# Another order of work at the two joints between projection and projection on TensorE, VectorE and ScalarE

**Profile.** The page is one execution under the profiler, slowest core; times in us unless marked ns, Lnnn a source line. Parts: engine busy times, 40 slices in busy tenths (PEclk is TensorE's granted clock), DMA queues, the critical chain, the costliest instruction groups (busy, mean ns, idle before and its releaser), DMA issues.

```text
span 2083.4 us, 28990 instructions
## 1 busy us (share of the span) xinstructions
PE 1943.6 (93%) x12014; PEld 1873.1 (90%) x12014; DVE 951.1 (46%) x1608; ACT 521.9 (25%) x1126; POOL 440.7 (21%) x211
## 2 busy tenths in 40 slices
PE   7899989998898897998989899999999999999996
PEld 7898979997687797997889789999999999999995
DVE  7852176675765428414352662332332332332245
ACT  6222212225653324202332441001001001001023
POOL 0000011131000134220023223333234143143130
PEclk9999999999988898998989999999999999999998
DMA  5143222122104311114311121111111011011032
GB/s 192 60 139 103 86 96 82 62 82 84 31 11 167 112 41 41 39 38 175 135 51 51 51 81 45 57 41 39 43 41 51 31 44 52 28 51 51 21 112 91
DMA packets 61949, 146.21 MB, mean 70 GB/s; under 512 B 4352, under 2 KB 34432, under 8 KB 60288
## 3 DMA queue, kind: packets, MB, share of 16 engines
q1 hardware_dynamic: 33952, 103.53, 14.7%
q10 hardware_dynamic: 27872, 40.88, 5.7%
HBM read 120.95 MB, written 23.44 MB: 69 GB/s over the span
## 4 chain that ended last, share of the span: by engine, by line
PE 80%; DVE 12%; issue 4%; ACT 4%; DMA 1%; ACTq 0%; SPq 0%; DVEq 0%
PE bank L199 22%; PE bank L202 22%; PE bank L203 22%; PE bank L1090 2%; PE bank L1101 1%; DVE acc L1789 1%; DVE NL L280 1%; PE bank L1060 1%; PE bank L915 1%; PE bank L967 1%; DVE hid_l L2285 1%; PE bank L737 1%; PE bank L266 1%; PE bank L796 1%; PE bank L906 1%
## 5 line engine op out<-in xcount | busy, mean ns | idle before, releaser
L202 PE MATMUL bank<-NL,w_hi 128*128 128x384 f32 x1800 | 610.1, 339 | 0.0
L199 PE MATMUL bank<-NH,w_hi 128*128 128x384 f32 x1608 | 549.1, 341 | 12.5 <-DVE NL L339 6.6
L203 PE MATMUL bank<-NH,w_lo 128*128 128x384 f32 x1608 | 544.3, 339 | 0.0
L579 POOL TENSOR_TENSOR w_hi<-w_raw,one 128x1024 fp32r<-128x1024 f32 x90 | 178.3, 1981 | 1113.7 <-PE bank L199 987.6
L202 PEld LDWEIGHTS bank<-NL,w_hi 128*128 128x128 f32 x1800 | 341.6, 190 | 2.4 <-issue 1.2
L199 PEld LDWEIGHTS bank<-NH,w_hi 128*128 128x128 f32 x1608 | 305.2, 190 | 15.3 <-DVE NL L339 6.7
L203 PEld LDWEIGHTS bank<-NH,w_lo 128*128 128x128 f32 x1608 | 304.7, 190 | 0.0
L581 POOL TENSOR_TENSOR w_lo<-w_raw,w_hi 128x1024 fp32r<-128x1024 f32 x90 | 235.6, 2618 | 7.1
L2268 DVE TENSOR_TENSOR ACC<-ACC,bank 128x384 f32<-128x384 f32 x240 | 132.0, 553 | 124.1 <-PE bank L203 124.0
L199 PE MATMUL bank<-hid_h,w_hi 128*128 128x384 f32 x528 | 181.4, 343 | 4.7 <-DVE ACC L2268 4.7
L203 PE MATMUL bank<-hid_h,w_lo 128*128 128x384 f32 x528 | 177.7, 337 | 0.0
(11 more groups left out here) (345 smaller groups left out, 2990.7 us busy)
## 6 DMA issues: line engine op xcount, KB each, us to landing
w_raw<-in_wall SPq DMA_DIRECT2D x130, 512.0 KB, 3.3
cK<-in_cmk SPq DMA_DIRECT2D x8, 1024.0 KB, 7.0
cV<-in_cmv SPq DMA_DIRECT2D x8, 1024.0 KB, 5.0
H<-in_xT SPq DMA_DIRECT2D x5, 1536.0 KB, 12.3
scratch_h<-H ACTq DMA_DIRECT2D x3, 1536.0 KB, 6.1
Hback<-scratch_h ACTq DMA_DIRECT2D x3, 1536.0 KB, 12.0
out_y<-Hback ACTq DMA_DIRECT2D x6, 768.0 KB, 3.6
Kb<-in_kc SPq DMA_DIRECT2D x6, 512.0 KB, 9.4
```

Of the source, the lines that this page charges most:

```text
L199: m = mm(out, ah, bh, start=(i == 0), stop=False)
L202: mm(out, ah, bl, start=False, stop=False)
L203: m = mm(out, al, bh, start=False, stop=(i == n - 1))
L579: pool.tensor_tensor(whi[s][:], raw[s % 2][:], bc(one[:, 0:1], [P, WI]), ALU.mult).then_inc(w_hi, 1)
```

**Old kernel.**

| | before |
|---|---|
| median of three runs | 2078.83 us (2076.47 to 2082.36) |
| the profiled execution | 2085.23 us, span 2083.4 us |
| TensorE busy | 1943.6 us, 93% |
| VectorE, ScalarE, GpSimd busy | 951.1, 521.9, 440.7 us |
| granted TensorE clock, mean | 0.959 |
| chain that ended last | TensorE 80%, VectorE 12%, ScalarE 4% |
| joint 1, 806 to 822 us: TensorE busy in four slices of 4 us | 3.08, 0.00, 0.00, 3.58 us |
| the same slices: granted clock | 1.00, 0.71, 0.50, 0.51 |
| GpSimd busy, 802 to 806 and 806 to 810 us | 3.92 and 3.92 us of 4 |
| joint 1, `post(1)` on VectorE | 4.85 us (scale), then 5.45 us (residual) |
| joint 1, `post(2)` on VectorE | 3.35 us, then 3.42 us |
| joint 1, TensorE, first unit of `second` | starts 824.97 us, last matmul 828.99 us |

**Computes.**

```
mix = concat(y_ssd, y_att) @ w_out
h   = x + rms_norm(mix, g_post_mix)
qx  = rms_norm(h, g_pre_x) @ wq_x          # joint 1: w_out, two norms, wq_x
ox  = cross_attention(qx, mem_k, mem_v)
h   = h + rms_norm(ox @ wo_x, g_post_x)
hn  = rms_norm(h, g_pre_ffn)               # joint 2: wo_x, two norms, w_gate / w_up
f   = (silu(hn @ w_gate) * (hn @ w_up)) @ w_down
h   = h + rms_norm(f, g_post_ffn)
```

**Modification.** TensorE takes the sums of the new residual's squares later in its list: `x_sum` of chunk 0 after unit 23 instead of after unit 22 of the first projection, those of chunks 1 and 2 after units 3 and 7 of the second instead of 1 and 5. VectorE takes `low` of chunk 0 after the add of unit 19 instead of 18, `low` of chunk 1 after that of unit 23 instead of 22, the second add of chunk 0's squares after `post(1)` instead of ahead of it, and the adds of chunk 1 after `post(2)` instead of ahead of it. ScalarE takes the second half of chunk 0's squares behind `post_std` of chunk 1 (still ahead of unit 21), those of chunk 1 behind the high parts of chunk 2, and at joint 2 the first gate's Silu ahead of the scale of chunk 1. The first four units of `fourth` get a wait for the banks that they write. The argument `base` isn't used.

```diff
--- before.py
+++ after.py
@@ -1024,15 +1024,14 @@
                         post_pe(pe, z0)
                     if q == 20:
                         post_pe(pe, z0 + 1)
-                    if q == 22:
-                        x_sum(pe, p0)
+                x_sum(pe, p0)
                 for q in range(n_second):
                     second(q)
                     if q == 0:
                         post_pe(pe, z0 + 2)
-                    if q == 1:
+                    if q == 3:
                         x_sum(pe, p0 + 1)
-                    if q == 5:
+                    if q == 7:
                         x_sum(pe, p0 + 2)
 
             joined_pe(first, second, 0, P_X, 24)
@@ -1145,6 +1144,8 @@
             def fourth(q):
                 if q % 4 == 0:
                     pe.wait_ge(n_lo, SPLIT_FF + 2 * (q // 4 + 1))
+                if q < 4:
+                    pe.wait_ge(lin_ev, 24 * 3 + q + 1)
                 up_unit(q, 0, 0, I_FF + 1)
 
             joined_pe(third, fourth, 3, P_FF, 12)
@@ -1565,7 +1566,7 @@
                 for i in range(i0, i1):
                     x_square(act, p, i)
 
-            def joined_act(first, z0, p0, gain, keep=None):
+            def joined_act(first, z0, p0, gain, base, keep=None):
                 for q in range(24):
                     first(q)
                     if q == 16:
@@ -1573,25 +1574,26 @@
                     if q == 18:
                         rows(p0, z0, gain)
                         squares(p0, 0, 2)
-                    if q == 19:
-                        squares(p0, 2, 4)
                     if q == 20:
                         post_std(act, z0 + 1)
+                        squares(p0, 2, 4)
                     if q == 22:
                         rows(p0 + 1, z0 + 1, gain)
-                        squares(p0 + 1, 0, 2)
-                        x_std(act, p0)
                     if keep and q in (18, 22):
                         keep(q // 4 - 4)
-                squares(p0 + 1, 2, 4)
+                x_std(act, p0)
+                squares(p0 + 1, 0, 2)
                 post_std(act, z0 + 2)
-                x_std(act, p0 + 1)
                 rows(p0 + 2, z0 + 2, gain)
                 if keep:
                     keep(2)
+                squares(p0 + 1, 2, 4)
+                if keep:
+                    gate(0)
+                x_std(act, p0 + 1)
                 squares(p0 + 2, 0, 2)
 
-            joined_act(lambda q: lin_post(act, 0, 0, q, g("MIX"), G_POSTMIX), 0, P_X, G_PREX)
+            joined_act(lambda q: lin_post(act, 0, 0, q, g("MIX"), G_POSTMIX), 0, P_X, G_PREX, I_WQ)
             squares(P_X + 2, 2, 4)
             x_std(act, P_X + 2)
 
@@ -1673,8 +1675,7 @@
                     act.wait_ge(f_dn, 24 * (gi - 1))
                 act_f(g(f"hid_h{gi % 2}{f}")[:, cs(c)], g(f"hr{n % 2}")[:], ACT.Copy).then_inc(f_hh, 1)
 
-            joined_act(lambda q: lin_post(act, 2, 1, q, g("QX"), G_POSTX), 3, P_FF, G_PREF, keep)
-            gate(0)
+            joined_act(lambda q: lin_post(act, 2, 1, q, g("QX"), G_POSTX), 3, P_FF, G_PREF, I_FF, keep)
             gate(1)
             squares(P_FF + 2, 2, 4)
             hid_high(0)
@@ -2153,21 +2154,18 @@
                     post_add(dve, pair, q)
                     if q == 16:
                         post(0)
-                    if q == 18:
+                    if q == 19:
                         low(0)
-                    if q == 19:
                         x_add(dve, p0, 1)
-                        x_add(dve, p0, 2)
                     if q == 20:
                         post(1)
+                        x_add(dve, p0, 2)
                         x_add(dve, p0, 3)
-                    if q == 22:
-                        low(1)
-                x_add(dve, p0 + 1, 1)
-                x_add(dve, p0 + 1, 2)
-                x_add(dve, p0 + 1, 3)
+                low(1)
                 second(0)
                 post(2)
+                for i in (1, 2, 3):
+                    x_add(dve, p0 + 1, i)
                 second(1)
                 low(2)
                 second(2)
```

**After the run.** New time over old: 1.0057, so slower.

The changed kernel is slower. Over seven runs of each, the median went from 2082.03 to 2096.37 us; the ratio is 1.0057 with a 95% interval of 1.0038 to 1.0076, that is 11.9 us (7.9 to 15.8) on 2082 us. The two profiled executions took 2085.23 and 2093.31 us.

What follows compares the result with a forecast made beforehand. TensorE was taken to bound the kernel. Per joint, waits of 17 to 18 us and restarts of 4 to 5, against about 18 before, made 4 us longer, 8 for both: 2087 us, range 2076 to 2096.

Steps and rivals of the forecast that it cites:

- TensorE would reach chunk 0's sum at 813 us instead of 809, and the adds would be done at 826 instead of 818.3: At chunk 0's sum of squares: unit 23 fills the wait, VectorE's adds come later; the wait becomes 12 to 13 us.
- The cause named: On VectorE: chunk 0's low part waits for unit 19's square, then meets GpSimd's splitting; beside it eight instructions took 10.47 us.
- The wait of 3.56 us at the results' sum of chunk 2 would go: At chunk 2's results' sum: unit 23's square is added in time, so the 3.56 us wait and its restart go.
- slow restart: TensorE after a joint's wait: half clock, 0.52 us instead of 0.33 us per matmul; restarts 4 to 5 us per joint.
- A new wait of 4 to 6 us at chunk 1's sum: Chunk 1's adds come at about 850 us, TensorE by about 845: 4 to 6 us wait, 2 to 3 us restart.
- The sum, 4 us per joint: Per joint: waits 17 to 18 us and restarts 4 to 5, against about 18 before; 4 us longer, 8 for both.
- first wait: TensorE's wait at chunk 0's sum of squares: 9.34 us before, forecast at 12 to 13 us.
- ScalarE's extra table loads at joint 2 would stay hidden: On ScalarE at joint 2: the extra table loads should stay hidden; no size given.
- The strongest other way: GpSimd hardly holds VectorE, adds done by 818 us: both waits shrink, each joint gains 6 us, about 2066 us.

**Why the prediction was right, and where its sizes were off.**

The forecast was a kernel slower by 8 us (2087 us, from the 2078.83 us of before), since VectorE's first low part would run into GpSimd's weight splitting and chunk 1's adds would come too late. It is slower by 11.9 us (ratio 1.0057, 1.0038 to 1.0076). On the 2078.83 us from which the forecast started, the ratio gives 2090.7 us; the median of the seven runs as it stands, 2096.37 us, lies 0.4 us above the forecast's range, which ended at 2096.

**The main cause is the first low part on VectorE**, eight instructions that write the low-order part of chunk 0's new residual. Taken behind unit 19's add, it loses the 4 us in which VectorE was idle and meets GpSimd's weight splitting: 13.53 us instead of 4.32. With that one move undone, and all else changed, the kernel is back at the time of before (ratio 0.9995, 0.9979 to 1.0011). It is not the only cause: with chunk 1's squares and adds put back instead, the ratio is 1.0022 (1.0005 to 1.0039). Point by point:

- *TensorE would reach chunk 0's sum at 813 us instead of 809, and the adds would be done at 826 instead of 818.3.* Right: 812.7 and 826.1 us. The wait was put at 12 to 13 us and was 13.55, against 9.34 before.
- *The cause named: the low part starts late and runs into GpSimd's splits.* Right. With the splits of the second projection's first weights held back until chunk 0's adds were done, the low part took 4.32 us and the sum began 11 us sooner; with the low part put back, the sum began 5 us sooner. The third weight block, which unit 23 frees early, was not in the argument: the new places of the sums on TensorE alone, with the other engines in the old order, make the sum 3.9 us later and leave the time as it was (ratio 0.9997, 0.9979 to 1.0016). The sum slipped by 7.8 us; with the low part put back, and the third block still early, some 3 us of that remain.
- *The wait of 3.56 us at the results' sum of chunk 2 would go, as unit 23's square would be added in time.* The wait went: 0 and 0.20 us at the two joints. But the add is done no sooner, at 833.13 us instead of 832.82 at joint 1. TensorE comes later: its first unit of the next projection ends at about 833.2 us instead of 829.3, and the results' sum starts at 833.18 us instead of 832.88. What is saved is the slow restart behind that wait.
- *A new wait of 4 to 6 us at chunk 1's sum.* Right: 4.71 us at both joints. With chunk 1's squares and adds put back ahead of chunk 2's residual it is gone, and the ratio falls from 1.0057 to 1.0022; not to 1, and at joint 2 a wait of 3.19 us at chunk 2's sum takes its place.
- *The sum, 4 us per joint.* Undersized. The waits at the joints grew from 12.90 to 18.26 us and from 13.09 to 18.23 us, 10.5 us together. In the slow restarts matmuls start 0.32 us apart instead of 0.17 (granted clock 0.50 from 852 to 856 us after the change, 1.00 from 840 to 844), so they cost about half of their length, an estimate: before, they last 3.4 and 6.0 us at joint 1 and 3.9 and 3.3 us at joint 2; after, 3.8 and 6.0, 3.5 and 5.5 us. That is 8.3 us before and 9.4 after, 1.1 more, and 11.6 us in all, beside 11.9 measured. Missed were about 1 us of the first wait and the second joint before, whose restarts cost 3.6 us and not 5.
- *ScalarE's extra table loads at joint 2 would stay hidden.* No wait of TensorE for them shows: behind the joint it waits 1.2 us in all up to 1410 us, for the adds of the down projection.
- *The strongest other way: adds done by 818 us, 6 us gained per joint.* The adds were done at 826.1 us. In the run with the splits held back the sum began at about 815 us, and the waits at the joint were still 17 us instead of 18.3: the splits came later and took chunk 1's low part from 4.31 to 14.02 us, and chunk 1's sum was then waited for by 10.87 us. So adds that are done early are not by themselves worth 6 us, as the splits then meet other work of VectorE. What VectorE would gain with no splits beside it at all, no run shows.

The traces also show where in the joint the time is lost. Counted from the results' sum of chunk 0, the fourth unit of the next projection starts its last matmul after 67.0 us before and 64.2 us after the change (joint 2: 65.8 and 64.2 us): so far the changed kernel is ahead, as unit 23 runs inside the wait and one slow restart is saved. For the ninth unit, behind all the sums, it is 88.5 us before and 94.3 us after (joint 2: 88.1 and 93.9 us), 5.8 us behind at each joint. The wait at chunk 1's sum and its slow restart lie between the two. With the first low part put back the fourth unit gets there after 59.3 and 59.6 us, far enough ahead to pay for the same wait (4.79 and 4.55 us): 89.1 and 88.2 us for the ninth.

Over both joints the waits shrank by 6.5 us at the results' sum and by 0.6 us at chunk 2's sum, and grew by 8.2 us at chunk 0's sum and by 9.4 us at chunk 1's. Either growth is nearly as large as the 10.5 us by which all of them together grew, which is why two partial undoings bring back 12.9 and 7.3 us, together more than the whole loss. Both undone together were not run; whether that kernel would be faster than before stays open.

**What to carry to other kernels.**

Before an operation is moved behind another on one engine, look at what the engine did in the slot that is left: in VectorE's idle time ahead of unit 19's square the low part took 4.32 us, behind it 13.53 us. A unit that is moved into a wait also brings forward all that it triggers; here a weight split on GpSimd, which made chunk 0's sum 3.9 us later when the sums were moved on TensorE alone, so that the time stayed as it was. And a sum that is asked for later helps only if the chain that makes it isn't moved later as well: compare both times, arrival and readiness, for each wait, the new ones behind it included.

**What the runs showed of the hardware.**

In these traces VectorE's and GpSimd's instructions of this kind (two inputs from SBUF on VectorE) run by turns, one for one, not beside each other at half speed. Chunk 0's low part is eight instructions of 0.54 us, which took 13.53 us after the change. In the timeline of shorter windows the first four start 0.5 us apart, from 799.08 us on; from the fourth, at 800.67 us, they start 2.2 to 2.7 us apart, one for each GpSimd instruction of 2.0 to 2.6 us. GpSimd in turn waits where VectorE's instructions are long: its low split took 5.33 us beside `post(1)` before, instead of 2.60:

```profile
808.24 5.33 POOL L581 TENSOR_TENSOR w_lo<-w_raw,w_hi 128x1024 fp32r<-128x1024 f32 x1
```

For their length, short instructions so lose most: 0.54 us became 2.2 to 2.7 us, while the scaling in `post(1)` went from 3.35 to 4.85 us. The Trainium skill, "SBUF — State Buffer", section "SBUF: two separate sides", says that the two engines share a pair of ports under an exclusive lock, held for a whole instruction, so that the other blocks; the trace agrees, with these numbers.

A unit of 24 matmuls at a granted clock of 1.00 took 4.20 us in the profile of before, 4.16 in that of after and 4.24 in that of TensorE's part alone (spacing of ScalarE's squares in the first projection of joint 1, as at 782.59 - 778.39 us before). That is up to 2% between profiled executions, in a stretch in which TensorE does not wait, so a change of half a per cent is not to be read from two total times; the waits and the ratio over many runs are what can be compared. The spacing also changes within an execution: before, units behind the sums of joint 1 took 4.16 us. What makes the spacing differ stays open.
